# Finer waits at the seams of a transformer kernel's stages, and work moved about the norms

### Which function is being tuned?

```python
def hybrid_layer(x, norm_gain, w_in, w_out, rel_bias, cos, sin):
    proj = rms_norm(x, norm_gain) @ w_in          # 1024 -> 4096: q, k, v, gate, twice
    ya = chunked_rel_attention(aq, ak, av, rel_bias)
    yr = chunkwise_retention(rq, rk, rv, cos, sin) # rotary angles: positions x inv_freq
    y = concatenate([ya * silu(ag), yr * silu(rg)])
    return x + y @ w_out

def first_block(x, ...):
    for layer in range(2):
        x = hybrid_layer(x, ...)
    return rms_norm(x, final_gain)

def second_block(h, ...):
    for layer in range(2):
        h = h + 0.5 * swiglu_ffn(rms_norm_2(h, ffn1_norm[layer]), ...)   # up 2 x 2816, down
        u = rms_norm_2(h, mix_norm[layer])
        if layer < 1:
            h = h + conformer_conv(u, ...)                               # pw1, 31 taps, pw2
        else:
            h = h + stick_breaking_attention(u @ attn_w_q, k_shared, v_shared) @ attn_w_o
        h = h + 0.5 * swiglu_ffn(rms_norm_2(h, ffn2_norm[layer]), ...)
        if layer == 0:
            k_shared, v_shared = split(rms_norm_2(h, kv_norm) @ w_kv)
    return rms_norm_2(h, final_norm)
```

### Which lines change?

It changes seven things. The positions are loaded ahead of the first layer's weight stream. In `up0` the third chunk's high part is made ahead of the norm's scale. The first angle table is made between the first and the second pair of chunks of the first layer, the second after them. The value projections of the shared keys and values use two sets of banks, 0 to 3 and 4 to 7. The split for `up2` is done in halves, each after its half of `v1`. TensorE's wait for the update of x at a seam is one for each slot, the first without the last chunk's tiles. Sums of squares and rows are placed one or two steps of k later.

```diff
--- before.py
+++ after.py
@@ -407,8 +407,8 @@
         for l in range(DEPTH):
             u0 = ATT_UNITS * l
             if l == 0:
+                sp.dma_start(pos_raw[:, :], positions.partition_broadcast(P)).then_inc(pos_loaded, 16)
                 stream("att_in0", w_feat[0, 0:6], 1)
-                sp.dma_start(pos_raw[:, :], positions.partition_broadcast(P)).then_inc(pos_loaded, 16)
             else:
                 stream(f"att_in{l}", w_feat[l, 0:6])
             stream(f"att_v{l}", w_tok[l, 0:2])
@@ -605,11 +605,16 @@
             def pair(i, last=False, first_pair=False):
                 if not (first_pair and second_rounded):
                     high_part(name, i, 1)
+                rounded_ahead = first_pair and name == "up0"
+                if rounded_ahead:
+                    high_part(name, i + 1, 0)
                 if norm and first_pair:
                     norm_root(name)
                 if not first_pair:
                     finish(i, 0)
-                if not last:
+                if rounded_ahead:
+                    pass
+                elif not last:
                     high_part(name, i + 1, 0)
                 elif following:
                     high_part(following, 0, 0)
@@ -786,7 +791,7 @@
         feed_forward(1, "k")
         layer("k", nothing, norm=True)
         for half in range(2):
-            layer(f"v{half}", values_by_token(f"v{half}", sb_v[:, :, SEQ * half:SEQ * (half + 1)]))
+            layer(f"v{half}", values_by_token(f"v{half}", sb_v[:, :, SEQ * half:SEQ * (half + 1)], 4 * half))
         act.wait_ge(v_ready, v_no["v1"] + 1)
         act.dma_start(v_spill, sb_v[:, :, :]).then_inc(spilled, 16)
         feed_forward(2, "q")
@@ -1007,7 +1012,6 @@
             wait_rms(name)
             body = scaled(name, qk)
             body(0)
-            body(1)
             if l == 0:
 
                 dve.wait_ge(pos_loaded, 16)
@@ -1018,9 +1022,9 @@
                     parts.append(math.floor(rest / step) * step)
                     rest -= parts[-1]
                 parts.append(rest)
-                ang, turns, pos_f = tmp[:, 0, :], tmp[:, 2, :], tmp[:, 3, :]
-                then(nc.vector.tensor_copy(pos_f, pos_raw[:, :]))
-                for t, (ahead, quarter) in enumerate([(0.25, 0.5 * math.pi), (0.0, 0.0)]):
+                turns, pos_f = tmp[:, 2, :], tmp[:, 3, :]
+
+                def angles(t, ahead, quarter):
                     ang = tmp[:, t, :]
                     then(nc.vector.tensor_scalar(ang, pos_f, col("inv_freq"), None, ALU.mult))
                     then(nc.vector.tensor_scalar(turns, ang, 1.0 / turn, ahead, ALU.mult, ALU.add))
@@ -1031,6 +1035,12 @@
                                                             op0=ALU.mult, op1=ALU.add))
                     then(nc.vector.tensor_scalar(ang, ang, quarter, 3.1415925, ALU.add, ALU.min))
                     nc.vector.tensor_scalar(ang, ang, -3.1415925, None, ALU.max).then_inc(angles_ready, 1)
+
+                then(nc.vector.tensor_copy(pos_f, pos_raw[:, :]))
+                angles(0, 0.25, 0.5 * math.pi)
+            body(1)
+            if l == 0:
+                angles(1, 0.0, 0.0)
 
             gate_arguments(name, 2, gates_before[name])
             name, u0 = f"ret_in{l}", ATT_UNITS * l
@@ -1256,10 +1266,11 @@
         invert_root("k")
         wait_rms("k")
         pairs_of("k", scaled("k", sb_k))
-        dve.wait_ge(chunk_done, first["up2"])
         dve.wait_ge(x_split, KD * split_no["up2"])
-        for j in range(KD):
-            split(j, "ffn1_norm1", x_split)
+        for half in range(2):
+            dve.wait_ge(chunk_done, first["v1"] + half + 1)
+            for j in range(KD // 2 * half, KD // 2 * (half + 1)):
+                split(j, "ffn1_norm1", x_split)
         feed_forward(2, "k", "q", "q", "mix_norm1")
         invert_root("q")
         wait_rms("q")
@@ -1380,21 +1391,20 @@
             if norm == "att_in0":
                 fitted = [{KD - 1: sums}, {2: rows}]
             elif norm == "up0":
-                fitted = [{1: lambda: norm_sums("final_gain"), 4: lambda: norm_rows("final_gain")},
+                fitted = [{3: lambda: norm_sums("final_gain"), 6: lambda: norm_rows("final_gain")},
                           {4: sums, KD - 1: rows}]
             elif norm:
-                fitted = [{KD // 2: sums, KD - 1: rows}, {}]
-
-            if norm == "up0":
-                pe.wait_ge(x_updated, updates["final_gain"] + KD)
-            elif norm and updates.get(norm) is not None:
-
-                pe.wait_ge(x_updated, updates[norm] + KD)
+                fitted = [{KD - 2: sums}, {0: rows}]
+
+            updated = updates.get("final_gain" if norm == "up0" else norm)
+            two_a_chunk = norm in ("att_in1", "up0", "up1", "up3")
 
             def pair(i, first_pair=False):
                 for s in range(2):
                     if not isinstance(uses[name] + i, int) or uses[name] + i:
                         pe.wait_ge(banks_free[s], uses[name] + i)
+                    if first_pair and updated is not None:
+                        pe.wait_ge(x_updated, updated + KD - (1 - s) * (2 if two_a_chunk else 1))
                     if first_pair and s == 0 and split_name:
                         two_tiles(name, i, s, x_split, KD * split_no[split_name], fitted[0])
                     elif first_pair and s:
@@ -1413,15 +1423,17 @@
                     if after_pair:
                         after_pair(i)
 
-        def values_layer(name):
+        def values_layer(name, bank=4, freed=None):
 
             for half in range(2):
                 pe.wait_ge(lo_ready, first[name] + half + 1)
                 for kk in range(KD // 2):
                     k, at = KD // 2 * half + kk, SEQ * kk
                     for t in range(ST):
+                        if freed is not None and k == 0 and t % 2 == 0:
+                            pe.wait_ge(banks_free[t // 2], freed)
                         tok = slice(P * t, P * (t + 1))
-                        ins = product(ps[:, 4 + t, :], x_hi[:, k, tok], x_lo[:, k, tok],
+                        ins = product(ps[:, bank + t, :], x_hi[:, k, tok], x_lo[:, k, tok],
                                       w_hi[:, half, at:at + SEQ], w_lo[:, half, at:at + SEQ],
                                       k == 0, k == KD - 1)
                 ins.then_inc(chunk_done, 1)
@@ -1632,9 +1644,9 @@
         down_layer(1, "k")
         layer("k", "k", "k")
         pe.wait_ge(rms_ready, sum_no["k"] + 1)
-        values_layer("v0")
+        values_layer("v0", 0, uses["k"] + 2)
+        values_layer("v1")
         pe.wait_ge(v_ready, v_no["v0"] + 1)
-        values_layer("v1")
         layer("up2", None, "up2")
         down_layer(2, "q")
         pe.wait_ge(v_ready, v_no["v1"] + 1)
```

### What did one profiled run look like?

One profiled execution on the slowest core, in us unless ns is written; L12 is line 12 of the kernel. 1 busy time (PEld: TensorE's weight loads), 2 busy tenths in 40 slices (PEclk: granted clock), 3 DMA queues, 4 the chain that ended last, 5 costly groups with the idle time before them and its releaser, 6 DMA issues.

```text
span 2682.8 us, 30280 instructions
## 1 busy us (share of the span) xinstructions
PE 2547.7 (95%) x11680; PEld 2006.8 (75%) x11680; DVE 1054.3 (39%) x1579; ACT 710.5 (26%) x912; POOL 996.0 (37%) x322
## 2 busy tenths in 40 slices
PE   7998999989999999889999999999999889999998
PEld 5766787667788888547888877788887656788886
DVE  4473714647422315765223210422311365523311
ACT  2333223322222222132222222222222353222221
POOL 3321243212444343004443444344443564444442
PEclk9999999989999999999999999999999898999999
DMA  4221122202222232412222233322224001222222
GB/s 144 100 79 63 63 97 100 79 28 75 94 94 94 87 102 94 118 57 82 94 98 90 87 117 114 122 94 94 80 96 168 32 1 48 80 102 101 79 95 77
DMA packets 42033, 235.83 MB, mean 88 GB/s; under 512 B 5344, under 2 KB 5344, under 8 KB 21472
## 3 DMA queue, kind: packets, MB, share of 16 engines
q1 hardware_dynamic: 41808, 232.60, 25.2%
q10 hardware_dynamic: 144, 2.10, 0.2%
HBM read 222.86 MB, written 6.29 MB: 85 GB/s over the span
## 4 chain that ended last, share of the span: by engine, by line
PE 80%; issue 9%; DVE 7%; ACT 2%; POOL 2%; SPq 0%; DMA 0%; DVEq 0%; ACTq 0%; POOLq 0%
PE ps L1327 24%; PE ps L1329 24%; PE ps L1328 24%; PE ps L1675 2%; POOL w_lo L481 1%; PE ps L1600 1%; PE ps L1686 1%; DVE sq_sum L851 1%; PE ps L1661 1%; ACT w_hi L579 1%; DVE conv_out L1215 1%; DVE tmp L1215 1%; PE ps L1533 1%; PE ps L1512 0%; PE ps L1521 0%
## 5 line engine op out<-in xcount | busy, mean ns | idle before, releaser
L481 POOL TENSOR_TENSOR w_lo<-raw,w_hi 128x2048 fp32r<-128x2048 f32 (+1 forms) x212 | 901.0, 4250 | 1587.5 <-ACT w_hi L579 1587.5
L1327 PE MATMUL ps<-x_hi,w_hi 128*128 128x512 f32 x2048 | 810.9, 396 | 37.9 <-DVE x_lo L843 22.0
L1329 PE MATMUL ps<-x_hi,w_lo 128*128 128x512 f32 x2048 | 800.6, 391 | 0.0
L1328 PE MATMUL ps<-x_lo,w_hi 128*128 128x512 f32 x2048 | 800.2, 391 | 0.0
L1327 PEld LDWEIGHTS ps<-x_hi,w_hi 128*128 128x128 f32 x2048 | 386.4, 189 | 133.0 <-issue 29.4
L579 ACT ACTIVATE w_hi<-raw 128x2048 fp32r<-128x2048 f32 (+1 forms) x220 | 385.4, 1752 | 378.9 <-PE ps L1329 363.7
L1329 PEld LDWEIGHTS ps<-x_hi,w_lo 128*128 128x128 f32 x2048 | 386.2, 189 | 81.6
L1328 PEld LDWEIGHTS ps<-x_lo,w_hi 128*128 128x128 f32 x2048 | 386.8, 189 | 77.3
L953 DVE TENSOR_TENSOR tmp<-ps,rms_b 128x512 f32<-128x512 f32 x88 | 60.9, 692 | 596.6 <-PE ps L1329 580.5
L1327 PE MATMUL ps<-hid_hi,w_hi 128*128 128x512 f32 x704 | 278.1, 395 | 0.0
L1329 PE MATMUL ps<-hid_hi,w_lo 128*128 128x512 f32 x704 | 278.1, 395 | 0.0
(11 more groups left out here) (192 smaller groups left out, 2475.4 us busy)
## 6 DMA issues: line engine op xcount, KB each, us to landing
raw<-in_w_up SPq DMA_DIRECT2D x88, 1024.0 KB, 4.9
raw<-in_w_down SPq DMA_DIRECT2D x64, 704.0 KB, 4.1
raw<-in_w_feat SPq DMA_DIRECT2D x24, 1024.0 KB, 4.9
raw<-in_w_pw SPq DMA_DIRECT2D x12, 1024.0 KB, 5.1
raw<-in_w_tok SPq DMA_DIRECT2D x8, 1024.0 KB, 4.9
raw<-in_w_out SPq DMA_DIRECT2D x8, 1024.0 KB, 5.0
shifted<-conv_in SPq DMA_DIRECT2D x80, 67.5 KB, 2.0
bias<-in_bias_t SPq DMA_DIRECT2D x8, 512.0 KB, 6.0
```

Source lines behind the costliest of these rows:

```text
L481: nc.gpsimd.tensor_tensor(w_lo[:, s, 0:w], raw[:, s, 0:w], w_hi[:, s, 0:w].bitcast(f32), ALU.subtract).then_inc(lo_ready, 1)
L1327: nc.tensor.matmul(out, hi, src_hi, start=start, stop=False, skip_group_check=True)
L1328: nc.tensor.matmul(out, hi, src_lo, start=False, stop=False, skip_group_check=True)
L1329: return nc.tensor.matmul(out, lo, src_hi, start=False, stop=stop, skip_group_check=True)
```

### What were the times without the change?

| what | value |
|---|---|
| median of 3 runs (lowest to highest) | 2685.44 us (2681.49 to 2686.80) |
| the profiled execution's own time | 2684.59 us |
| its span | 2682.8 us |
| granted TensorE clock, mean | 0.978 |
| TensorE products busy | 2547.7 us (95%) |
| VectorE busy | 1054.3 us (39%) |
| GpSimd busy | 996.0 us (37%) |
| ScalarE busy | 710.5 us (26%) |
| share of DMA on the chain that ended last | 0% |

### What was predicted before the run?

TensorE, busy 95% of the span, was taken as the bound, so only its gaps count. Terms 5.1 + 3.6 + 2.3 + 4.6 + 7 + 8 + 3.5 = 34 us, less 3, gave 2654 us, 2645 to 2666 in 8 of 10 cases.

### What happened to the run time?

The edit saved 1.1% of the run time.

| | before | after |
|---|---|---|
| median | 2685.30 us (4 runs, 2681.49 to 2686.80) | 2653.15 us (4 runs, 2651.03 to 2654.28) |
| ratio, 95% interval | | 0.9888 [0.9875, 0.9901] |
| span of the profiled execution | 2682.8 us | 2649.2 us |

The account below looks back on a forecast made before the run.

Parts of the forecast that it names:

- waits removed: At the edited seams: TensorE's waits of 5.1, 3.6, 2.3, 4.6, 8 and 3.5 us go, without the clock's 7 us.
- four long gaps: TensorE's gaps at up0's third chunk, before the first value projection, before v1, and at up2's split.
- TensorE alone sets the time, and only its gaps can be won: Whole kernel: TensorE is busy 95% of the span; only standstill, or slow running just after it, can be won.
- 5.1 us go in the first up projection: up0, third chunk: with rounding ahead, banks read at 671.77 bound it, against a start at 676.88; about 5.1 us go.
- 3.6 us go before the first value projection: First value projection: half the angles moved ahead bring the gates about 6 us sooner; about 3.6 of 4 us go.
- 2.3 us go ahead of the second value projection and 4.6 us behind it, in `up2`: Before v1, two bank sets take 2.51 us less 0.2; at up2, splitting in halves takes 3.11 plus 1.46.
- 8 us go by the finer waits for x and 3.5 by the later sums, as two terms: Seams behind output projections, pw2 and down projections: about 8 us from last updates; later sums 2.6, plus 0.9 in up0.
- The clock gives back about 7 us behind four long gaps: Behind the four longer gaps: slow products, 0.63 us against 0.39, cost 1.6 to 2 us each time, about 7 us.
- 3 us come back as small waits, such as held-up VectorE steps: Deduction from the sum: 3 us for returning waits, such as small VectorE steps held up while GpSimd rounds.
- The other side, rows a step later delay the third chunk: Seams: later rows delay scale and third chunk; 4 us late at eight seams gives about 2700 us; slower: 0.02.

### Why was the prediction right, and where it was only right in sum?

The main cause: TensorE was busy 95% of the span and stood still at seams between stages; the change took most of these gaps away. The trace before has 30.0 us of waits at the places that were edited, and the trace after has 2.4 of them left. The medians fell by 32.2 us, from 2685.3 to 2653.15 us; 2654 had been forecast.

Undoing the parts one at a time, and measuring only the stages that each touches, gives what each is worth:

| undone in the changed kernel | TensorE's waits came back | its stages took longer |
|---|---|---|
| finer waits for x, and sums placed later | 10.7 us | 14.1 us |
| two bank sets for the shared values, and the split in halves | 7.1 us | 9.3 us |
| angle tables in two parts | 4.3 us | 6.5 us |
| third chunk of the first up projection rounded ahead | 4.6 us | 5.3 us |

The waits are 26.7 us together, close to the 27.6 that the change removed. The lengths, 35.2 us together, hold the clock too, and that moves without an edit: the stage with the angles took 280.0 to 285.2 us in six changed kernels that have the same code for it.

The profiled difference of 33.6 us in the forecast's own terms:

| term | forecast | measured in the two traces |
|---|---|---|
| waits removed | 27.1 us | 27.6 us |
| waits come back | 3 us | 2.6 us |
| half clock beside the four long gaps | 7 us | 6.8 us |
| half clock elsewhere, outside the stick-breaking attention | nothing | 4.5 us gained |
| half clock in the stick-breaking attention | nothing | 3.4 us lost |

Together the measured terms are 32.9 of the 33.6 us; the clock's terms are half of the change in the time at half clock, so they are estimates.

- *TensorE alone sets the time, and only its gaps can be won.* Right: its product count is the same, and the chain's share of "issue" fell from 9% to 3%.
- *5.1 us go in the first up projection (`up0`), as its third chunk then waits for banks and not for rounding.* Right: the wait fell from 7.06 to 2.09 us, 4.97 less, and what it ends with is VectorE's reading of the banks. With the edit undone the wait was 7.06 again and the stage 5.3 us longer.
- *3.6 us go before the first value projection.* The 4.00 us went whole; with the angle tables put back behind the second pair of chunks they came back.
- *2.3 us go ahead of the second value projection and 4.6 us behind it, in `up2`.* They did, 2.51 and 4.57 us; the stage gained 11.9 us, of which undoing these parts lost 9.3.
- *8 us go by the finer waits for x and 3.5 by the later sums, as two terms.* In amount right: with only the single wait put back 8.4 us of waits returned. As separate terms wrong. Behind output projections VectorE's last sum of squares ends at a time that TensorE's start doesn't change. With the fine wait kept and the sums put back, TensorE waited 2.49 us at the sum, where the old kernel waited 1.38 and then 0.88, and the stages lost 13.8 us of the 14.1 that both edits are worth, 8.9 of the 10.7 in waits.
- *The clock gives back about 7 us behind four long gaps.* Right in amount: spells at half clock beside those gaps fell from 17.1 to 3.4 us, worth half of 13.7, 6.8 us; the one that stayed is behind the 2.09 us left in `up0`. This is an upper bound, as 2.4 us of the spell in `up0` passed while TensorE still stood. The forecast also read the first product behind each of the four gaps at 0.75 to 0.80 us; behind the gap of 4.00 us it took 0.47, and the slow ones, of 0.63, began at 94.48 us, two products later. And a long gap doesn't bring its spell each time: with the bank sets and the split undone, the product behind a gap of 3.09 us took 0.50 us and no spell followed.
- *3 us come back as small waits, such as held-up VectorE steps.* In amount right, 2.6 us. Such a step was seen, 3.52 us for one of 0.16, but it cost TensorE 0.35 us. The larger parts were 1.14 us for a DMA in the convolution and 0.9 us more at a wait in the second layer's retention.
- *What the sum left out.* The step that failed is that the clock would pay back only behind the removed gaps. The time at half clock changed in stages that nothing edited: 37.5 to 54.6 us of it in the stick-breaking attention, for 141.7 to 150.4 us of time, with TensorE idle for 23.6 to 25.1 us in all eight profiled kernels. The changed kernel's profile has the longest of the eight; against the kernel before it has 6.8 us more at half clock and took 3.7 us longer. Outside it the time at half clock fell by 8.9 us more than beside the four gaps, and the gain was 37.3 us against the 31 of the forecast. That the total came out at 2653 is luck in so far as these two nearly cancelled.
- *The other side, rows a step later delay the third chunk.* It didn't happen: after the change no wait for a low part of the weights over 0.42 us is in the trace.

The clock also decides how far a total can be trusted. The changed kernel with the single wait put back has 8.4 us more of waits and took 2649.9 us; with the rounding behind the norm it has 5 us more and took 2647.4. Both are faster than the changed kernel's 2653.15 in total, and their profiles have that attention at 142.0 and 141.9 us against 150.4. So these runs don't show that either edit gains in the total; they show that it removes its waits. What decides in which of these forms an execution runs was not tested; the two pairs of totals of one and the same program, 8 to 9 us apart, show that it isn't the code alone. That the change as a whole is faster stands outside this spread: its runs, 2651.0 to 2654.3 us, lie 27 us and more below those of the kernel before, 2681.5 to 2686.8.

### What carries over to other kernels?

Where TensorE is the bound, add up its gaps by seam, and price each long one at its length; add half of the half-clock time that the trace shows behind it, knowing that this part can fall away in the next execution. Before splitting a wait, look for what ends last behind the seam: here it was a sum on another engine, and the early start paid only together with moving its consumer. Judge edits worth a few tenths of a per cent by the waits in the stage they touch: here untouched stages moved by 5 to 9 us from one profile to the next, and the total with them.

### What did the runs show of the hardware?

The same wait of 2.21 us, in the same place, was followed by half clock in one kernel and by full clock in another. TensorE's timeline before the change, the product after the wait and a later one:

```profile
237.72 0.88 PE L1521 MATMUL ps<-ident,score 128*128 128x128 f32 x3 [2.21 <-ACT tmp L719]
...
239.67 0.63 PE L1327 MATMUL ps<-w_hi,x_hi 128*128 128x512 f32 x1
```

And after the change:

```profile
231.69 0.52 PE L1533 MATMUL ps<-ident,score 128*128 128x128 f32 x3 [2.21 <-ACT tmp L724]
...
233.20 0.39 PE L1340 MATMUL ps<-w_hi,x_lo 128*128 128x512 f32 x1
```

The granted clock was 0.50 from 239 to 240 us before the change and 1.00 from 233 to 234 us after it: at 0.63 us a product runs at the 1.2 GHz level, at 0.39 us at 2.4 GHz. The Trainium skill ("TensorE: Matmul & The Clock Gate", section "What's actually happening") says of a kernel's start that the number of slow products differs from run to run of the same kernel, according to the phase in which it starts. These rows, well behind the start, fit that. The spread of the stick-breaking attention 2 ms into the kernel, 141.7 to 150.4 us with waits of 0.8 to 2.1 us all through it, may have the same cause; no run here shows it.
